# Casting the odd weight slices in three tiles and storing them in the third; GpSimd's part of the norms begins one tile later

**Profiler page.** The page is one execution under the profiler, slowest core; times in us unless marked ns, Lnnn a source line. Parts: engine busy times, 40 slices in busy tenths (PEclk is TensorE's granted clock), DMA queues, the critical chain, the costliest instruction groups (busy, mean ns, idle before and its releaser), DMA issues.

```text
span 3467.5 us, 52143 instructions; the slowest of 8 cores (3451.3 to 3467.5 us)
## 1 busy us (share of the span) xinstructions
PE 3295.9 (95%) x18132; PEld 1561.3 (45%) x18459; DVE 1356.9 (39%) x2127; ACT 1237.6 (36%) x2014; POOL 486.9 (14%) x494
## 2 busy tenths in 40 slices
PE   4899799879999999999999999999999999999997
PEld 3444345334544454444544445444544445444453
DVE  3221454235431644234442444325443354424443
ACT  2111444234422553225522455215432255223541
POOL 0000000000000311014110131003110041101400
PEclk8999999989999999999999999999999999999999
DMA  9977999987764643555444653446435564446432
GB/s 204 215 170 137 198 231 198 212 231 223 192 200 176 210 166 123 188 180 200 156 150 154 215 190 135 163 169 217 158 132 191 165 220 148 146 161 214 164 139 75
DMA packets 103836, 617.10 MB, mean 178 GB/s; under 512 B 14240, under 2 KB 22688, under 8 KB 48544
## 3 DMA queue, kind: packets, MB, share of 16 engines
q1 hardware_dynamic: 82128, 522.24, 43.3%
q0 software_dynamic: 12240, 82.58, 15.6%
q10 hardware_dynamic: 9216, 8.92, 0.8%
HBM read 608.70 MB, written 87.56 MB: 201 GB/s over the span
## 4 chain that ended last, share of the span: by engine, by line
PE 81%; DMA 7%; ACT 4%; DVE 4%; issue 3%; POOL 0%; SPq 0%; DVEq 0%; another core or an unknown queue 0%; ACTq 0%; POOLq 0%
PE ps L690 52%; PE ps L769 14%; PE ps L801 3%; PE ps L832 3%; DMA sb_hid<-ascratch 3%; PE ps L928 2%; DMA sb_wslots<-wscratch 2%; DMA sb_wslots<-w_kv 1%; PE ps L735 1%; PE ps L745 1%; PE ps L703 1%; PE ps L706 1%; ACT sb_gv L1204 1%; ACT sb_sq L1052 1%; DMA wscratch<-sb_xg 1%
## 5 line engine op out<-in xcount | busy, mean ns | idle before, releaser
L690 PE MATMUL ps<-sb_xg,sb_wslots 128*128 128x512 bf16 x3510 | 776.3, 379 | 6.1 <-DVE sb_hid L1349 2.2
L690 PEld LDWEIGHTS ps<-sb_xg,sb_wslots 128*128 128x128 bf16 x3584 | 350.0, 98 | 425.0 <-issue 5.0
L769 PE MATMUL ps<-sb_hid,sb_wslots 128*128 128x512 bf16 x2415 | 533.3, 379 | 2.5
L690 PE MATMUL ps<-sb_gv,sb_wslots 128*128 128x512 bf16 x2302 | 509.5, 380 | 11.9 <-DVE sb_hid L1366 9.2
L690 PE MATMUL ps<-sb_xn,sb_wslots 128*128 128x512 bf16 (+1 forms) x1954 | 452.8, 377 | 30.9 <-DMA sb_wslots<-w_kv 16.7
L1349 DVE TENSOR_TENSOR sb_hid<-ps,sb_tmpf 128x512 bf16<-128x512 f32 x330 | 228.2, 692 | 581.4 <-PE ps L690 468.9
L769 PEld LDWEIGHTS ps<-sb_hid,sb_wslots 128*128 128x128 bf16 x2464 | 241.2, 98 | 290.6
L690 PEld LDWEIGHTS ps<-sb_gv,sb_wslots 128*128 128x128 bf16 x2352 | 230.3, 98 | 287.3 <-issue 11.8
L690 PEld LDWEIGHTS ps<-sb_xn,sb_wslots 128*128 128x128 bf16 x2016 | 191.2, 99 | 253.6 <-issue 59.2
L1052 ACT ACTIVATE sb_sq<-sb_hr 128x512 bf16<-128x512 f32 x320 | 196.0, 616 | 281.9 <-DVE sb_hr L1546 271.0
L690 PE MATMUL ps<-sb_hid,sb_wslots 128*128 128x512 bf16 x1251 | 291.2, 379 | 1.7
(11 more groups left out here) (164 smaller groups left out, 3211.2 us busy)
## 6 DMA issues: line engine op xcount, KB each, us to landing
sb_wslots<-wscratch SPq DMA_DIRECT2D x300, 1024.0 KB, 5.8
sb_wslots<-wscratch SPq DMA_DIRECT2D x100, 704.0 KB, 4.1
wscratch<-sb_wslots SPq DMA_DIRECT2D x42, 1024.0 KB, 19.1
sb_hid<-ascratch SPq DMA_DIRECT2D x256, 135.8 KB, 4.6
sb_wslots<-ffn_w_gu POOLq DMA_DIRECT2D x27, 1024.0 KB, 22.3
sb_wslots<-w_in POOLq DMA_DIRECT2D x18, 1024.0 KB, 12.9
sb_hr<-x SPq DMA_DIRECT2D x8, 2048.0 KB, 10.9
y<-sb_hr SPq DMA_DIRECT2D x8, 2048.0 KB, 8.9
```

The costliest lines, as they stand in the source:

```text
L690: ins = e.matmul(po[:, 0:n], wv[:, c, cc * P:(cc + 1) * P], src[:, c, 0:n], start=c == 0, stop=c == DC - 1)
L769: ins = e.matmul(po[:, :], wv[:, j, :], hid[:, j, :], start=j == 0, stop=j == FC - 1)
```

**Old kernel.**

| | before |
|---|---|
| time, median of 3 runs | 3460.51 us (lowest 3459.6) |
| profiled execution, its own time | 3469.07 us |
| its span on the slowest core | 3467.5 us (cores 3451.3 to 3467.5) |
| PE busy | 3295.9 us (95%), 18132 matmuls |
| VectorE, ScalarE, GpSimd busy | 39%, 36%, 14% |
| DMA moved | 617.10 MB, mean 178 GB/s |
| granted TensorE clock, mean | 0.986 |

**Task.**

```python
h = x
h = h + 0.5 * swiglu(rms_norm(h, ffn1_norm), ffn1_w_gu, ffn1_w_down)      # d_ff 2816
n = rms_norm(h, mix_norm)
a_val, a_gate, b_u, b_v, g_a, g_b = split(n @ w_in + b_in)                # six times 1024
y_a = silu(layer_norm(causal_conv31(a_val * sigmoid(a_gate)))) @ w_a_out
y_b = (gelu(b_u) * spatial_gate(layer_norm(gelu(b_v)))) @ w_b_out         # chunks of 128 tokens
h = h + (sigmoid(g_a) * y_a + sigmoid(g_b) * y_b) @ w_out
h = h + cross_attention(rms_norm(h, xattn_norm), rms_norm(mem, mem_norm)) # 4 heads, 256 memory tokens
h = h + 0.5 * swiglu(rms_norm(h, ffn2_norm), ffn2_w_gu, ffn2_w_down)
return rms_norm(h, final_norm)
```

**Modification.**

`late` slices are cast in tiles 0, 1 and 2 and stored in tile 2, so tile 1 has casts and no stores, and tile 2 has 19 casts where it had loads, and 19 stores. GpSimd issues the casts of tile 2 behind the halo copies of tile 1. `POOL_FROM` goes from 2 to 3: in tile 2 TensorE sums the squares itself and VectorE does the LayerNorm's arithmetic.

```diff
-POOL_FROM = 2
+POOL_FROM = 3
@@ class Tables, __init__
-        self.begin += 2 * [len(self.plan)]
+        self.begin += 3 * [len(self.plan)]
@@ cast
-        return w < self.begin[1] or w < self.begin[2] and self.late(w)
+        return w < self.begin[1] or w < self.begin[3] and self.late(w)
@@ stored
-        return self.cast(w) and w >= self.begin[0] and (w >= self.begin[1] or not self.late(w))
+        return self.cast(w) and w >= self.begin[0] and (w >= self.begin[2] or not self.late(w))
@@ pool_program
-            if it == 0:
-                casts(tables.begin[1], tables.begin[2])
+            if it < 2:
+                casts(tables.begin[it + 1], tables.begin[it + 2])
@@ pe_program
-                ffn_down(8 * [0])
+                ffn_down([0, 1, 1, 1, 1, 1, 1, 1] if it < POOL_FROM else 8 * [0])
```

**Effect.** The kernel needs nearly the same time, 0.41% more.

The changed kernel is slower by 0.4%: the ratio of its runs to those of the kernel before is 1.0041, 95% interval 1.0027 to 1.0054, which is about 14 us. Its three runs took 3472.3, 3472.61 and 3479.29 us; those of the kernel before, on the same occasion, 3459.6 to 3460.5.

A forecast was written before the change was run, and what follows sets the result against it. TensorE and the DMA engines were taken to bound the kernel by turns; -13 us (second tile) + 9 (sums on TensorE) + 6 (third-tile stalls) = +2 us, hence 3463 us, range 3446 to 3483.

The forecast's parts named there:

- What bounds the kernel: Where the change acts, TensorE and the DMA engines bound by turns; late DMAs lose some 33 us in the second tile.
- The traffic: 19 stores leaving the second tile take 53 us of DMA time away; stores and casts add 121 us to the third.
- The stalls in the third tile: At the third tile's convolution stacks land later: 6 us of stalls, a third of the second tile's 17.6 us.
- the strongest way to a slower end: Third tile's convolution waits 17.6 us at a lower clock, second tile gets back only 5 us: about 3484 us.
- The rival, that the stores' place in SyncE's queue makes the stacks late: Follow-up expectation, third tile's convolution: stores moved behind the first stacks cut the stack wait below 6 us; no chance given.
- The gain in the second tile: Second tile gets back 13 us: about 12 of 17.6 us of waits at its convolution, and 1 by the clock.
- The norms' sums: In the third tile, 42 summing matmuls return from Pool to TensorE at 0.22 us each, adding 9 us on the path.

The follow-up runs named there:

- the norms' part: Kernel before with POOL_FROM raised from 2 to 3 and the third tile's first-FFN sums given back to TensorE, casts and stores as before: ratio 1.0026.

**Why the prediction held its range, and the term that it mis-sized.**

The cause of the outcome: the third tile, which ran without a stall at the full clock, is now held up at its convolution as the second was, and does more sums besides. On the mean of 8 cores it takes 430.5 us in place of 406.2. Of these 24.3 us, 7.9 are the norms' sums on TensorE (414.1 us with that part alone), 6.9 the casts that replace loads (421.0 us with casts but no stores there), and 9.5 the stores. The second tile gives back 17.7 us in this pair of traces (329.5 to 311.8). So moving casts and stores nearly cancels out: it costs 16.4 us in the third tile and saves 17.7 in the second, or 13.4 on the average of more traces (below). More than half of the 14 us that the runs show is the norms' part: alone it made the kernel 9 us slower (ratio 1.0026, 1.0009 to 1.0043). That interval and the changed kernel's overlap, so the runs by themselves do not show that the move costs anything.

The forecast was a plus of 2 us, 3463 us, in a range of 3446 to 3483; measured was a plus of about 14 us (ratio 1.0041, 1.0027 to 1.0054), with runs of 3472.3 to 3479.29 us. The range holds them because it was wide, 37 us; the sum was too low by some 12 us, and one term makes nearly all of that.

*What bounds the kernel.* It was said that the second tile loses time to late DMAs, and that the third has DMA time to spare. The first is right: without its stores the second tile's DMA share fell from 0.82 to 0.66, and its wait for stacks from 13.7 to 4.9 us on the mean of the cores. The second holds for the average of the third tile, and not for the stretch of its convolution.

*The traffic.* It was said that 53 us of DMA time would leave the second tile and 121 reach the third. The second tile's went from 0.82 of 336.0 us to 0.66 of 314.7, that is from 276 to 208 us, 68 less. The third tile's share from its mixer on rose from 0.50 of 294.0 us to 0.81 of 316.2 us, that is from 147 to 256 us: 109 more. This step was good for the third tile and somewhat low for the second (one core each).

*The stalls in the third tile: the step that failed.* 6 us were put in, a third of the 17.6 us that the second tile had lost at its convolution, on the ground that the third tile inherits no backlog and that a DMA share of 0.91 lies under TensorE's on average. Measured were 14.0 us of waiting for stacks (13.2 to 15.1 by core), and about 2 more with the clock that fell (0.984 to 0.988 over the tile, 1.00 before): 430.5 - 414.1 = 16.4 us. The 2 us show in the trace of the slowest core: right behind the longest wait two groups of matmuls took 3.61 and 2.68 us that take 1.84 and 1.83 in the kernel before. The average over the tile hid the stretch that matters. In the kernel before, SyncE's queue alone already took 60% of the 16 DMA engines around the third tile's convolution (1125 to 1195 us). Of the ten slices from the mixer's start to the end of the convolution, five are cast and stored now. The fourth stack, which is the first that has to wait for one of the three buffers, landed in 20.7 us in place of 5.2, and 9.1 to 14.2 us of each core's wait are for it. No backlog came over from the first FFN, where the share was 0.46 and 0.58 (1000 to 1100 us, slowest core); from 1100 to 1150 us it was 0.98, and the wait became as long as the second tile's (13.7 us before). The prediction had named this as the strongest way to a slower end, 3484 us: the third tile waits as the second did. That half came true; its other half, that the second tile gets back only 5 us, did not.

*The rival, that the stores' place in SyncE's queue makes the stacks late.* It holds in part. With three stores moved from ahead of the first stacks to ahead of the next three, the landing of the first fell from about 16 to 11 us, that of the fourth stayed at 20, and the wait was 15.0 us; but those stores had landed on all 8 cores before the fourth stack was issued, and what was under way then were two casts and two loads, the loads late since they had waited for those stores to free their slots. With the stores issued early and none between the stacks, the wait was 9.7 us and the tile 427.4 us. So some 4 of 14 us hang on where the stores stand, and a store can delay a stack by the slot that it holds, though it has landed by then. The casts, which go through another queue, cost 5.2 us of waiting by themselves. The Trainium skill says of this (DMA: Bandwidth & Descriptors, "Issuing engines are not separate DMA queues") that DMAs from ScalarE, SyncE and GpSimd end on the same 16 DMA engines and interleave; the trace agrees, since GpSimd's casts alone took the fourth stack from 5.6 to 13.2 us.

*The gain in the second tile.* 13 us were forecast, 17.7 traced. The forecast read the slowest core of one execution, which took 336 us; the mean of the cores was 329.5. Over more executions it was right: three traced ones with the stores in that tile, of kernels that do the same work there, took 329.5, 326.8 and 324.3 us for it, three without the stores 311.8, 311.7 and 317.0, which is 13.4 us on the average. Of the waits at the convolution 12 us were to come back, and in the first pair 10.5 did (stacks 13.7 to 4.9, ScalarE behind them 6.4 to 4.7). An 11.3 us wait for the tile's first weights, which the forecast took for a fixed cost, stood on three cores of eight (11.3, 9.5 and 6.2 us). It was on no core with the change, on one core when only the norms' part was changed (3.8 us), on none when the stores were put back into that tile, and on five when the stores of the third tile were issued early (2.6 to 10.3 us), which leaves the second tile as the change has it. So it comes and goes from one execution to the next, and the stores of that tile don't decide it.

*The norms' sums.* 42 matmuls at 0.22 us made 9 us; measured were 7.9, and VectorE had room for the LayerNorm as said. The fourth and the eighth tile came out 0.9 and 1.6 us shorter (1.2 and 1.6 with the norms' part alone), which was not forecast; its cause is not known.

*What stays open.* By the tiles of the two traced executions the change costs 2.7 us on the mean core (3459.6 to 3462.3), by the runs 14 us on the slowest. Part of that is the traced execution of the kernel before: it took 3469.07 us, above the 3459.6 to 3460.5 of its other runs there. With the 13.4 us above in place of 17.7, the tiles give -13.4 + 7.9 + 16.4 - 2.5 (fourth and eighth tile), some 8 us on the mean core. The runs agree: in eight runs of the kernel before on another occasion the mean of the cores was 3454.9 us and the slowest core on average 6.6 us above it; in the three of the changed kernel they were 3464.0 us and 9.2 us. That makes 9 us for the mean core and 3 for the spread, but the runs are not from one occasion. The norms' part alone, beside those eight, took 3461.2 us on the mean core, 6.3 more. The move of casts and stores without the norms' part was not run, so what it costs by itself, about 3 us by these figures, is a difference and not a measurement.

**What to carry to other kernels.**

A transfer that was too much for one stage is not free in the next one because that one's average DMA share is 0.50: look at how many large transfers are under way, and at the landing times, in the stretch where small transfers that TensorE waits for (here the stacks, with three buffers) share the DMA engines with them. A store that has landed in time can still do harm, if the loads that waited for its slot then start together. A cast of f32 weights costs about 2.2 times the DMA time of what SyncE's queue moves here, bf16 loads for the most part (6.3 to 6.6 against 2.9 us a megabyte), so one more cast in place of a load pays only where DMA time is really idle in that stretch. Size a gain on the mean of all cores, and of more than one execution, not on the slowest core of one.

**What the runs showed of the hardware.**

The traffic of another queue reaches far into the landing of a small transfer, and the busy share hardly tells it. From its issue to its landing, the fourth stack found the 16 DMA engines 0.93 and 0.94 busy in the two kernels without casts in that tile, where it landed in 5.6 and 5.2 us, and 0.96 to 0.99 busy in the four with casts, where it took 13.2 to 20.7 us (landings are medians, shares means over 8 cores). What goes with the landing is the number of transfers of 1 MB under way when the stack was issued: one load, 5.2 and 5.6 us; a cast and one or two loads, 13.2 (the stores in the second tile) and 17.1 (the stores issued early); two casts and two loads, 20.2; a cast, two loads and two stores, 20.7. Whether one of them is a store made no visible difference. That this number decides is read from six kernels and was not tried by itself. Something else counts too: with the same cast and two loads under way, five cores of the run with the stores in the second tile took 14.6 us, the eight of the run with the stores early 17.1.
